# Attention of a hybrid diffusion trunk: other places for turns and row products, other engines for some copies, a ratio with two scalar operands

**Profile.** One profiled execution on the slowest core, in us unless ns is written; L12 is line 12 of the kernel. 1 busy time (PEld: TensorE's weight loads), 2 busy tenths in 40 slices (PEclk: granted clock), 3 DMA queues, 4 the chain that ended last, 5 costly groups with the idle time before them and its releaser, 6 DMA issues. The chain is left out here.

```text
span 1557.3 us, 21334 instructions
## 1 busy us (share of the span) xinstructions
PE 1281.8 (82%) x6616; PEld 959.7 (62%) x6616; DVE 936.4 (60%) x1322; ACT 751.2 (48%) x1241; POOL 360.1 (23%) x338
## 2 busy tenths in 40 slices
PE   7798798889999988777877699942799999999930
PEld 1575576757676665444445477742688888888830
DVE  0828875255555556676777444546553458789827
ACT  0435552156666666776768301102442346678612
POOL 0320402032000001444546522221011111112104
PEclk9999899989999999898999699865899999999975
DMA  8410201150000000232210132214653679899924
GB/s 346 134 55 34 64 36 60 36 199 8 8 8 10 1 16 1 70 109 87 99 54 1 55 143 95 82 54 162 245 177 106 222 242 332 325 345 397 332 45 198
DMA packets 68694, 194.34 MB, mean 125 GB/s; under 512 B 26352, under 2 KB 29424, under 8 KB 56464
## 3 DMA queue, kind: packets, MB, share of 16 engines
q1 hardware_dynamic: 62112, 169.77, 29.0%
q0 software_dynamic: 6512, 23.66, 6.4%
HBM read 163.05 MB, written 30.36 MB: 124 GB/s over the span
## 5 line engine op out<-in xcount | busy, mean ns | idle before, releaser
L981 DVE TENSOR_REDUCE NB<-ps 128x1 f32<-128x1280 f32 x128 | 190.6, 1489 | 105.8 <-PE ps L1104 63.8
L1123 PE MATMUL ps<-ident,EX 128*128 128x128 f32 x960 | 146.7, 286 | 28.1 <-POOL EX L818 4.7
L1123 PEld LDWEIGHTS ps<-ident,EX 128*128 128x128 f32 x960 | 113.3, 147 | 58.5 <-issue 37.9
L1563 DVE TENSOR_TENSOR wlo<-wraw,whi 128x1024 fp32r<-128x1024 f32 x112 | 133.4, 1225 | 22.4 <-ACT whi L1663 16.4
L1797 PE MATMUL ps<-whi,xTh 128*128 128x512 f32 x352 | 140.6, 399 | 4.8 <-DVE xTl L1727 4.8
L1663 ACT ACTIVATE whi<-wraw 128x1024 fp32r<-128x1024 f32 x112 | 117.9, 1060 | 43.0 <-PE ps L1797 30.2
L1797 PE MATMUL ps<-whi,xTl 128*128 128x512 f32 x352 | 138.4, 393 | 0.0
L1797 PE MATMUL ps<-wlo,xTh 128*128 128x512 f32 x352 | 138.3, 393 | 0.0
L883 ACT ACTIVATE EX<-ps,NB 128x1024 f32<-128x1024 f32 x96 | 107.0, 1115 | 1.1
L481 PE MATMUL ps<-whi,xhi 128*128 128x512 f32 (+1 forms) x224 | 90.8, 405 | 12.8 <-POOL wlo L244 12.7
L899 ACT ACTIVATE wt<-ps 128x512 f32<-128x512 f32 x128 | 76.0, 594 | 50.3 <-PE ps L1123 49.0
(11 more groups left out here) (280 smaller groups left out, 2884.0 us busy)
## 6 DMA issues: line engine op xcount, KB each, us to landing
wraw<-in_wexp SPq DMA_DIRECT2D x84, 1024.0 KB, 9.8
wraw<-in_w_in SPq DMA_DIRECT2D x32, 256.0 KB, 3.9
row_h<-in_ada_w SPq DMA_DIRECT2D x4, 2048.0 KB, 8.6
row_l<-in_ada_w SPq DMA_DIRECT2D x4, 2048.0 KB, 8.1
adar<-in_ada_w SPq DMA_DIRECT2D x2, 3072.0 KB, 18.0
xraw<-in_xT SPq DMA_DIRECT2D x4, 1280.0 KB, 20.9
row_l<-in_w_out SPq DMA_DIRECT2D x2, 2048.0 KB, 12.6
xt<-in_x SPq DMA_DIRECT2D x8, 512.0 KB, 3.5
```

The lines of the kernel that those rows point to most:

```text
L981: dve.tensor_reduce(NB[:, t % 4:t % 4 + 1], flat[:, T:2 * T] if t % 2 else flat[:, 0:T], AX.X, ALU.max, negate=True).then_inc(a2["mx_d"], 1)
L1123: mm = pe.transpose(ps[:, bank(slot), b * 256 + a * P:b * 256 + (a + 1) * P], EX[:, (2 * n + a) % 4, kt * P:(kt + 1) * P], ident[:, :])
L1563: eng.tensor_tensor(wlo4[:, u, :], wraw4[:, u, :], whi4[:, u, :].bitcast(F32), ALU.subtract).then_inc(a4[name], 1)
```

**Starting point.**

- median of 3 runs: 1564.28 us
- profiled execution, its span: 1559.1 us, 1557.3 us
- TensorE / VectorE / ScalarE / GpSimd busy in the span: 1281.8 / 936.4 / 751.2 / 360.1 us
- transposes of exponentials, L1123: 146.7 us, 960 of 286 ns
- maxima, L981: 190.6 us, 128 of 1489 ns
- copies to `wt`, VectorE L1017: 76.5 us, 112 of 683 ns
- copies to `wt`, ScalarE L899: 76.0 us, 128 of 594 ns

**Reference program.**

```
def gqa_attend(q, k, v):                       # 8 heads over 2 key-value heads
    s = einsum('bkgqd,bksd->bkgqs', qblk, k) * dh ** -0.5
    p = softmax(s, axis=-1)
    return einsum('bkgqs,bksd->bkgqd', p, v)

def diff_attend(q, k, v, lam):                 # 4 heads with two maps each
    s = einsum('bhmqd,bhmsd->bhmqs', qblk, k) * dq ** -0.5
    p = softmax(s, axis=-1)
    w = p[:, :, 0] - lam * p[:, :, 1]
    return einsum('bhqs,bhsd->bhqd', w, v)

def reference(...):                            # one layer, float32
    mod_l = silu(c) @ ada_w + ada_b            # sh1, sc1, g1, sh2, sc2, g2
    y_l = token_mixer(x * (1 + sc1) + sh1, ctx * (1 + csc1) + csh1, ...)
        # concat(RG-LRU, gqa_attend, rms_norm(diff_attend)) @ w_out
    x = layer_norm(ALPHA * x + g1 * y_l, ln1_g, ln1_b)
    f_l = moe_ffn(x * (1 + sc2) + sh2, ...)    # grouped top-2 of 16 experts
    x = layer_norm(ALPHA * x + g2 * f_l, ln2_g, ln2_b)
    return x
```

**Change tried.** Turns are placed by a table, HOST_STEPS, by how many a head has, in place of a formula. With two turns in a head they go from steps 0 and 1 to steps 2 and 7 of its twenty; the ten of a differential head go from 0, 1, 2, 3, 5, 6, 7, 9, 10, 11 to 0, 1, 3, 4, 5, 6, 8, 9, 10, 11. Row products move from steps 4, 11, 17 to 3, 8, 13 and their sums from 6, 13, 19 to 7, 12, 17; `rpart` gets two buffers, with a semaphore each for bias and store. In the differential units ScalarE copies steps 0, 2 and 4 (before: 1 and 3), and VectorE the others. The last operation of the ratio is a tensor_scalar with two scalar operands where it was a scalar_tensor_tensor.

```diff
--- before.py
+++ after.py
@@ -544,7 +544,7 @@
         OT = sb("OT", [P, 256], F32, p2)
         sbc = sb("sbc", [P, KD, 32], F32, p2)
         sel = sb("sel", [P, 32], F32, p2)
-        rpart = sb("rpart", [P, 512], F32, p2)
+        rpart = sb("rpart", [P, 2, 512], F32, p2)
         EX = sb("EX", [P, 4, T], F32, p2)
         wt = sb("wt", [P, 5, 512], F32, p2)
         E1a = sb("E1a", [P, T], F32, p2)
@@ -553,7 +553,7 @@
         E1 = (E1a, E1b)
 
         a2 = {n: sem(n) for n in (
-            "rowv_out", "adab_in", "row_in0", "row_in1", "wo_in0", "wo_in1", "wo_hi", "wo_lo", "bc_rdy", "lam_e",
+            "rowv_out0", "rowv_out1", "adab_in0", "adab_in1", "row_in0", "row_in1", "wo_in0", "wo_in1", "wo_hi", "wo_lo", "bc_rdy", "lam_e",
             "raw_in", "k0_in", "rep_d", "pt_full", "hi_d", "dve_free", "act_free", "sq_d", "ssq_d", "sg_d", "s_mm", "mx_d", "es_d", "e_d", "c_d", "sc_d", "add_d",
             "pv_mm", "ot_d", "subg_in", "sub_st", "sn_d")}
         NROW = 8
@@ -601,11 +601,12 @@
             d = h - GH + 1
             return k_turns(dif, d, (0, 1), (2 * d % 4 ^ 2, (2 * d + 1) % 4 ^ 2)) + q_turns(dif, d, (0, 1), (2 * d % 4, (2 * d + 1) % 4)) if d < DH else []
 
+        HOST_STEPS = {0: (), 2: (2, 7), 4: (2, 4, 7, 12), 5: (2, 4, 7, 9, 12), 8: (0, 2, 4, 5, 7, 9, 10, 12), 10: (0, 1, 3, 4, 5, 6, 8, 9, 10, 11)}
         first_turn, load_host = {}, {}
         for h in range(-1, HEADS):
             mine = turns_during(h)
             first_turn[h] = len(turns)
-            hosts += [(h, r * 13 // max(len(mine), 8)) for r in range(len(mine))]
+            hosts += [(h, HOST_STEPS[len(mine)][r] if h >= 0 else r) for r in range(len(mine))]
             turns += mine
             for x in mine:
                 load_host[x.load] = h
@@ -615,7 +616,7 @@
 
             return [r for r in range(first_turn[n // 4], first_turn[n // 4 + 1]) if hosts[r][1] == (n % 4) * NSTEP + j]
 
-        ROWS = {GH: ((0, 4, 6), (1, 11, 13), (2, 17, 19)), GH + 1: ((3, 4, 6), (4, 11, 13), (5, 17, 19)), GH + 2: ((6, 4, 6), (7, 11, 13))}
+        ROWS = {GH: ((0, 3, 7), (1, 8, 12), (2, 13, 17)), GH + 1: ((3, 3, 7), (4, 8, 12), (5, 13, 17)), GH + 2: ((6, 3, 7), (7, 8, 12))}
         SPLITS = (8, 10, 12, 14, 4 * (GH + 2) + 3, 4 * (GH + 3), 4 * (GH + 3) + 1, 4 * (GH + 3) + 2)
 
         def row_parts_at(n, j):
@@ -651,7 +652,7 @@
                     count += 1
         SLOTS = count
 
-        BY_ACT = ((0, 2, 4), (1, 3))
+        BY_ACT = ((0, 2, 4), (0, 2, 4))
         copied_by_act = {slot_step[NSTEP * n + j] for n in range(UNITS) for j in range(NSTEP) if j in BY_ACT[n >= DU]}
         dve_count = [sum(x not in copied_by_act for x in range(slot + 1)) for slot in range(SLOTS)]
 
@@ -740,11 +741,11 @@
             def load_bias(n):
 
                 sp.wait_ge(a2["dve_free"], free_count(slot_part[n]))
-                sp.dma_start(rpart[1:2, :], A["adab_rows"][:, n * 512:(n + 1) * 512]).then_inc(a2["adab_in"], 16)
+                sp.dma_start(rpart[1:2, n % 2, :], A["adab_rows"][:, n * 512:(n + 1) * 512]).then_inc(a2[f"adab_in{n % 2}"], 16)
 
             def store_row(n):
                 sp.wait_ge(a2["dve_free"], free_count(slot_sum[n]))
-                sp.dma_start(rowv_dram[:, n * 512:(n + 1) * 512], rpart[0:1, :]).then_inc(a2["rowv_out"], 16)
+                sp.dma_start(rowv_dram[:, n * 512:(n + 1) * 512], rpart[0:1, n % 2, :]).then_inc(a2[f"rowv_out{n % 2}"], 16)
 
             def load_wo(half):
 
@@ -782,7 +783,8 @@
                         load_wo(1)
                     store_row(r)
                 i += len(mine) + len(after)
-            sp.wait_ge(a2["rowv_out"], 16 * NROW)
+            for q in range(2):
+                sp.wait_ge(a2[f"rowv_out{q}"], 16 * NROW // 2)
 
         @block.gpsimd
         def _(pool):
@@ -950,15 +952,15 @@
 
                 slot = slot_part[n]
                 dve.wait_ge(a2["pt_full"], slot + 1)
-                if n:
-                    dve.wait_ge(a2["rowv_out"], 16 * n)
-                dve.tensor_copy(rpart[:, :], ps[:, bank(slot), :]).then_inc(a2["dve_free"], 1)
+                if n >= 2:
+                    dve.wait_ge(a2[f"rowv_out{n % 2}"], 16 * (n // 2))
+                dve.tensor_copy(rpart[:, n % 2, :], ps[:, bank(slot), :]).then_inc(a2["dve_free"], 1)
 
             def row(n):
 
                 slot = slot_sum[n]
                 dve.wait_ge(a2["pt_full"], slot + 1)
-                dve.tensor_scalar(rpart[0:1, :], ps[0:1, bank(slot), :], 1.0 if n in (4, 5) else 0.0, None, ALU.add).then_inc(a2["dve_free"], 1)
+                dve.tensor_scalar(rpart[0:1, n % 2, :], ps[0:1, bank(slot), :], 1.0 if n in (4, 5) else 0.0, None, ALU.add).then_inc(a2["dve_free"], 1)
 
             def turn_lo(r):
                 x, slot = turns[r], slot_turn[r]
@@ -986,8 +988,7 @@
                 dve.wait_ge(a2["e_d"], tile(n, 2 * a + 1) + 1)
                 ch.link(dve.tensor_reduce(SS[:, q % 8, :], SM[:, q % 8, :, :], AX.X, ALU.add))
                 ch.link(dve.reciprocal(RC[:, q % 8, :], SS[:, q % 8, :]))
-                dve.scalar_tensor_tensor(out=CC[:, q % 8:q % 8 + 1], in0=SS[:, q % 8, 0:1], scalar=lam[:, 5:6], in1=RC[:, q % 8, 1:2],
-                                         op0=ALU.mult, op1=ALU.mult).then_inc(a2["c_d"], 1)
+                dve.tensor_scalar(CC[:, q % 8:q % 8 + 1], SS[:, q % 8, 0:1], lam[:, 5:6], RC[:, q % 8, 1:2], ALU.mult, ALU.mult).then_inc(a2["c_d"], 1)
 
             def output(n):
                 q, head = 2 * n % 8, n // 4
@@ -1072,9 +1073,9 @@
             def row_sum(n):
 
                 slot = slot_sum[n]
-                pe.wait_ge(a2["adab_in"], 16 * (n + 1))
+                pe.wait_ge(a2[f"adab_in{n % 2}"], 16 * (n // 2 + 1))
                 slot_wait(slot)
-                pe.matmul(ps[0:32, bank(slot), :], sel[:, :], rpart[:, :], start=True, stop=True).then_inc(a2["pt_full"], 1)
+                pe.matmul(ps[0:32, bank(slot), :], sel[:, :], rpart[:, n % 2, :], start=True, stop=True).then_inc(a2["pt_full"], 1)
 
             def turn(r):
                 x, slot = turns[r], slot_turn[r]
```

**After the run.** Faster: a run takes 0.94% less time than it did.

The changed kernel takes 1551.02 us (median of 4 runs, 1548.07 to 1552.10) against 1565.42 us for the kernel before in the same series: a ratio of 0.9906, 95% interval 0.9886 to 0.9926, so 14 us less. The profiled execution has a span of 1546.2 us where it had 1557.3 us. The two profiled executions took 1548.1 and 1559.1 us, that is, both lie under the medians, the one of before by 6 us and the one of after by 3 us: differences between profiles are good to a few microseconds only.

What follows compares the result with a forecast made beforehand. TensorE was taken to set the pace in the first 32 units (busy 264 of 288 us), chains of waits in the 16 differential ones, with no engine full. 1564.3 - 5 - 9 = about 1550; predicted 1551 us, range 1540 to 1562.

Steps and rivals of the forecast that it cites:

- 16 units of 0.6 us: Differential units: copies and ratio together were expected to save 0.6 us a unit, given as 9 us in all.
- the second row buffer: Row products beside the differential heads: the buffer removes no wait by itself, only makes sums five steps nearer possible; no gain priced.
- Turns of the grouped heads: First 32 units: turns five steps apart find their PSUM bank free; 5 us of 13.7 us of TensorE waits gained.
- move to the next copy: Grouped heads: some of the 13.7 us of turn waits will shift to the next copy, so only 5 us counted.
- Copies: Differential units: steps 0, 2, 4 on ScalarE free VectorE of 0.68 us a unit and cost ScalarE 0.60 us.
- The averages over whole heads: Differential units, first 196 of 264 us: no engine full; TensorE busy 150, VectorE 140, ScalarE 140 us.
- strongest counter-case: Differential units: all wait for ScalarE, 0.6 us a unit later, fourth turn delays GpSimd's adds; 1569 us; chance of slower 0.13.
- Ratio: Differential units: last step, median 0.528 us over 32, falls to some 0.2 us each; 10 us less VectorE.
- Differential gain: 16 differential units: ratio and copies together shorten chains of waits by 0.6 us a unit, 9 us in all.

**Why the prediction came true in its total and not in its steps.**

The kernel was predicted at 1551 us and takes 1551.0 us, but two steps of the sum had the wrong sign and the rest of the gain was put far too low; the errors cancel, and that the total fits is luck. (The sum itself is loose too: 16 units of 0.6 us are 9.6 us and not 9, and 1564.3 less 5 less 9 is 1550.3.)

Three terms are needed below. Turns are the transposes that prepare queries and keys of the next head; the turn back is that of a unit's finished output; row products, each with a sum behind it, compute the rest of the modulation beside the differential heads. All of them take slots of the same two PSUM banks as the transposes of the exponentials, five steps to a unit and twenty to a head. The profiled executions lie up to 8 us under the median of their kernel, so gains are given by the timed medians where the two differ.

**The main cause** of the gain is that the row products and their sums were moved to other steps. With only these put back to their old steps (the second buffer kept) the changed kernel took 1575.4 us, 24 us more and above the kernel before; with only these moved the kernel before took 1549.3 us where it took 1561.1. Over three heads that alone took 12.7 us off the time in which TensorE was not busy (and put 6.6 us on its busy time, at a clock of 0.90 for 0.92), while waits of 12.3 us went: 5.0 us of the sum's product for VectorE's copy, 4.4 us of the transposes for the sum, and 2.9 us of the transposes in step 6 for the turn. Inside it, one move is the largest found: the first sum of each head left step 6, where VectorE already had a maximum, a ratio and a turn to do. Put everything of the row products back except that one sum and it is 1561.4 us, 14 us better. With the sum there, the transposes of the step needed the bank of the turn and waited up to 1.62 us for it; without it they followed the turn at once. The prediction had said that the second row buffer removes no wait and only makes nearer sums possible, and put no price on the new places. That is the term it missed.

**Turns of the grouped heads, forecast 5 us faster: 10 us slower.** The step that failed was that a turn whose neighbours are five steps away finds its bank free and nothing takes its place. The turn itself does, but at these places its own bank is needed two slots later by the turn back, which then waited for VectorE's half of the turn 7 times for 7.5 us in four heads, where the next turn had waited 4 times for 5.6 us. Two adjacent turns cost 2.4 us together, the two lone ones 1.7 us each. With the turns of the grouped heads alone put back, the kernel took 1536.7 us and the differential units did not change. Lone turns that do not stand right ahead of a turn back were not tried. The forecast had allowed for waits that "move to the next copy", but halved the gain where it should have been turned round.

**Copies, forecast as part of the gain: 6 to 9 us slower.** Handing a third copy to ScalarE was held to free VectorE where it mattered. In a differential unit without turns ScalarE is busy 10.8 of 12.2 us, VectorE 9.2; with the third copy the unit takes 13.3 us, because ScalarE does it between a scale and the next exponential and TensorE waits 1.84 us for it where it waited 1.44 us for VectorE's. The averages over whole heads, 140 us of ScalarE and 140 of VectorE in 196 us, had hidden that. With the copies alone put back the kernel took 1542.2 us, 8.9 us less, and the differential units together 5.9 us less. The forecast's own strongest counter-case, ScalarE becoming what all wait for, with 0.6 us a unit or 9.6 us in all, was right in its mechanism; it was outweighed.

**Ratio, right in its mechanism, its worth mis-sized.** Some 10 us less of VectorE was forecast, from 0.2 us each, which would be 11.6; they take 0.27 us each and 9.3 us came (18.0 to 8.7 us for 32). The scalar_tensor_tensor, with two tensor inputs, had ended with a GpSimd addition running beside it (1.02 us, against 0.22 us with GpSimd idle); the tensor_scalar ran its 0.27 us beside one. The Trainium skill (GPSIMD Engine Reference, Specifications) says that GpSimd shares its SBUF interfaces with VectorE and contends with VectorE instructions that have two SBUF inputs; these spans agree. But its worth was read beside ScalarE's wait for it, 8.1 us, and the whole differential gain was held to 9 us. In the full change that wait was 9.5 us, but this is the copies' doing: with the copies put back it was 2.2 us, and the new ratio added to the moved row products took it from 7.2 to 2.0 us. What the ratio brought was 4.5 us out of the full change and 11.2 us when added to the moved row products (5.6 and 13.5 us in the profiles), the second more than the wait that it removed.

**Differential gain, forecast 9 us: 22.1 us.** It has parts that the forecast did not price, and they are not simply additive. The medians of before in the several series lie 4 us apart, so the following differences are good to a few microseconds. Put back alone, the row products cost 24.4 us, the turns of the differential heads 8.8 and the ratio 4.5; added to the kernel before, the row products brought 11.8 us, and on top of them the ratio 11.2 or the turns 8.6. From unit 32 to unit 47 the profiled kernels took 232.7 us before; with the row products moved 224.4; with the new ratio too 210.9, or with the new turns of these heads instead 209.9; with both 204.7; and with the new copies 210.5.

Beside the waits TensorE's clock plays a part that the forecast had left out. In the kernel before TensorE idled 2.25 us, the granted clock was 0.57 in the 8 us that began inside this wait, and a row product took 2.96 us for 1.92. The mean granted clock of three heads rose from 0.92 to 0.99 and TensorE's time for the same products fell by 9 us, of the 19.8 us by which these heads got shorter. The new ratio, added to the moved row products, took 10.7 us off these heads: 10.4 us of TensorE's busy time, at a clock of 0.96 for 0.90, and almost nothing of its idle time. The Trainium skill (TensorE: Matmul & The Clock Gate, What's actually happening) says that the clock is gated by how busy the engine has been lately. In the kernel before the trace agrees: each of the seven stretches at 1.2 GHz in these heads began during a TensorE wait of 1.4 to 2.5 us or within 2 us behind it. But eight other waits of this size brought none, and with the new ratio the same wait of 2.24 us stood before a clock of 0.79 and not 0.57, so the waits by themselves do not tell where the clock falls. How much of the gain is the clock and how much the waits was not separated, as no run held one fixed.

The sum as measured in the profiles: 10.2 us lost up to unit 32, 22.1 us gained in the differential units, 0.8 us lost in the rest, 11.1 us of span. The timed medians differ by 14.4 us; the profiled run of before was 6 us under its median and that of after 3 us.

**What to carry to other kernels.**

Where engines walk one static order over two banks, ask of every piece that is moved who uses its bank two places later: pieces spread evenly cost more here than adjacent ones, as each stood two slots ahead of the turn back. Ask the same of a piece that comes between two others: a sum between a turn and the transposes made these wait for the turn. Do not judge a copy's engine by busy time over a mixed stretch; take the shortest clean period of the loop and see which engine fills it. And when a change has several parts, time each of them: here the two losing parts cost 14 and 9 us by the medians (10 and 6 in the profiles), which the total did not show. And see first whether the profiled run lies near the median: in two kernels here it lay 7 and 8 us under it, and the part in question looked smaller, or larger, than it was.

**What was not expected of the hardware.**

A 128x1 scalar_tensor_tensor on VectorE took 0.22 us with GpSimd idle and up to 1.03 us beside a GpSimd tensor_tensor in the kernel before (up to 1.125 us with only the row products moved); a 128x1 tensor_scalar with two scalar operands took 0.27 us in either case. In a stage in which no engine is full, a wait of TensorE can cost more than its length: in the kernel before the clock was 0.57 over 8 us that began inside a wait of 2.25 us. The same wait in a kernel with other pieces around it went with 0.79. So a small piece taken away or moved changes the length of instructions far from it: the same 887 to 890 products took from 141.0 to 159.9 us of TensorE, at mean clocks of 0.99 to 0.86, in kernels that compute the same.
